# Hybrid trunk on one core: kernel products of four groups into four partition groups of a bank, and layer 0's last input block around the chunk products

**Profile.** How to read it: one execution, slowest core, us unless ns; L and a number is a source line. 1 busy time by engine, 2 the same in 40 slices (tenths; PEclk the granted TensorE clock), 3 DMA queues, 4 the chain that set the end, 5 groups by cost and what they waited for, 6 DMA issues and landing times.

```text
span 1478.5 us, 19582 instructions
## 1 busy us (share of the span) xinstructions
PE 1398.3 (95%) x7079; PEld 1185.0 (80%) x7079; DVE 1170.9 (79%) x1040; ACT 951.4 (64%) x839; POOL 153.4 (10%) x194
## 2 busy tenths in 40 slices
PE   7879899998998799999999999999999999999994
PEld 6757899997787688878888888888888887888883
DVE  5785588445575788998888898889898888889884
ACT  5433534344453677877787787787787777778772
POOL 4921428000300100000000000000000000000001
PEclk9979999999989899999999999999999999999997
DMA  7343587784632899999999999999999999999992
GB/s 279 122 109 116 166 252 247 250 262 149 173 122 71 301 380 388 342 385 397 390 345 394 396 333 396 393 339 395 393 347 385 395 385 349 394 387 349 394 377 102
DMA packets 201216, 449.07 MB, mean 304 GB/s; under 512 B 10224, under 2 KB 33232, under 8 KB 201008
## 3 DMA queue, kind: packets, MB, share of 16 engines
q1 hardware_dynamic: 198320, 441.24, 82.3%
q0 software_dynamic: 2848, 7.21, 2.0%
HBM read 427.85 MB, written 19.40 MB: 303 GB/s over the span
## 4 chain that ended last, share of the span: by engine, by line
PE 86%; DVE 4%; POOL 4%; ACT 3%; DMA 2%; issue 1%; SPq 0%; ACTq 0%; POOLq 0%; DVEq 0%
PE psum L1490 27%; PE psum L1492 27%; PE psum L1491 27%; PE psum L1798 2%; DVE wlo L1322 1%; ACT whi L929 1%; DMA par<-in_params 1%; PE psum L1597 1%; PE psum L1596 1%; PE psum L1479 1%; ACT L929 1%; PE psum L1759 0%; DMA ya<-scratch_rows,row 0%; PE psum L1769 0%; POOL zT L583 0%
## 5 line engine op out<-in xcount | busy, mean ns | idle before, releaser
L1322 DVE TENSOR_TENSOR wlo<-ringM,whi 128x2048 fp32r<-128x2048 f32 x240 | 547.6, 2292 | 87.5 <-ACT whi L929 87.5
L929 ACT ACTIVATE whi<-ringM 128x2048 fp32r<-128x2048 f32 x240 | 458.3, 1915 | 91.3 <-PE psum L1492 91.2
L1490 PE MATMUL psum<-whi,xgh 128*128 128x512 f32 x896 | 354.4, 395 | 6.6 <-DVE wlo L1322 6.6
L1492 PE MATMUL psum<-whi,xgl 128*128 128x512 f32 x896 | 349.4, 390 | 0.0
L1491 PE MATMUL psum<-wlo,xgh 128*128 128x512 f32 x896 | 348.7, 389 | 0.0
L1322 DVE TENSOR_TENSOR wlo<-ringA,whi 128x2048 fp32r<-128x2048 f32 x96 | 219.3, 2290 | 16.6 <-ACT whi L929 16.0
L1003 DVE TENSOR_TENSOR llo<-ringA,lhi 128x1024 fp32r<-128x1024 f32 x122 | 146.2, 1240 | 103.5 <-ACT lhi L782 103.1
L782 ACT ACTIVATE lhi<-ringA 128x1024 fp32r<-128x1024 f32 x122 | 122.5, 1054 | 155.0 <-PE psum L1492 147.3
L1490 PEld LDWEIGHTS psum<-whi,xgh 128*128 128x128 f32 x896 | 168.3, 188 | 42.6 <-DVE wlo L1322 9.6
L1492 PEld LDWEIGHTS psum<-whi,xgl 128*128 128x128 f32 x896 | 168.1, 188 | 36.0
L929 ACT ACTIVATE whi<-ringA 128x2048 fp32r<-128x2048 f32 x96 | 184.0, 1917 | 19.9 <-PE psum L1492 19.9
(11 more groups left out here) (276 smaller groups left out, 1713.9 us busy)
## 6 DMA issues: line engine op xcount, KB each, us to landing
ringM<-in_moe_w_up SPq DMA_DIRECT2D x96, 1024.0 KB, 9.0
ringM<-in_moe_w_down SPq DMA_DIRECT2D x80, 1024.0 KB, 7.9
ringM<-in_moe_w_gate SPq DMA_DIRECT2D x64, 1024.0 KB, 9.0
ringA<-in_moe_w_gate SPq DMA_DIRECT2D x48, 1024.0 KB, 7.7
ringA<-in_moe_w_down SPq DMA_DIRECT2D x32, 1024.0 KB, 8.6
ringA<-in_w_in SPq DMA_DIRECT2D x20, 1024.0 KB, 5.4
ringA<-in_moe_w_up SPq DMA_DIRECT2D x16, 1024.0 KB, 6.4
ringA<-in_ffn_w_gate SPq DMA_DIRECT2D x11, 1024.0 KB, 6.2
```

The source lines that it names most:

```text
L929: s.activation(whi[:, mt % RS, :], ringM[mt % RM], ACT.Copy).then_inc(whi_ready, 1)
L1322: v.tensor_tensor(wlo[:, mt % RS, :], ringM[mt % RM], whi[:, mt % RS, :].bitcast(F32), ALU.subtract).then_inc(wlo_ready, 1)
L1490: m(o, ah, bh, start=start, stop=False, skip_group_check=True)
L1492: return m(o, al, bh, start=False, stop=stop, skip_group_check=True)
```

**Old kernel.**

| what | value |
|---|---|
| time, median of 3 runs | 1478.96 us (1478.89 to 1483.48) |
| the profiled execution, own time / span | 1480.3 us / 1478.5 us |
| PE, DVE, ACT, POOL busy, share of the span | 95%, 79%, 64%, 10% |
| 60 to 80 us: PE, DVE, POOL busy; PE clock | 12.45, 5.75, 18.73 us of 20; 0.89 |
| 80 to 100 us: PE, DVE, POOL busy; PE clock | 15.36, 19.48, 4.04 us of 20; 0.77 |
| 100 to 120 us: PE, DVE, POOL busy; PE clock | 19.53, 14.24, 3.00 us of 20; 0.83 |
| chain that ended last, by engine | PE 86%, DVE 4%, POOL 4%, ACT 3%, DMA 2% |

**Computes.**

```
for layer in range(DEPTH):
    xn = rms_norm(h, norm1_g[layer])
    proj = xn @ w_in[layer]                       # 256 x 1024 @ 1024 x 2304
    qa, ka, va, qr, kr, vr, gr, us = jnp.split(proj, cuts, axis=-1)
    ya = mixer_dilated(qa, ka, va, ...)           # rms_norm and rotary of q and k first
    yr = mixer_retention(qr, kr, vr, gr, ...)
    yc = mixer_ssm(us, ...)
    mixed = jnp.concatenate([ya, yr, yc], axis=-1)
    h = h + mixed @ w_out[layer]
    h = h + (swiglu if layer is even else moe_swiglu)(rms_norm(h, norm2_g[layer]), ...)
...
# mixer_ssm: 16 groups, 16 channels each, 64 complex states
_, _, h_re, h_im = lax.associative_scan(combine, (at_re, at_im, x_re, x_im), axis=1)
y = (jnp.einsum('gcp,bsgp->bsgc', c_re, h_re)
     - jnp.einsum('gcp,bsgp->bsgc', c_im, h_im) + d_skip * uf)
```

**Modification.** The kernel products of one k for all four q go to partitions 0, 32, 64 and 96 of bank 7, and are evicted after the last of them, where before four rounds shared banks 6 and 7 in turn. In layer 0 the two halves of block 3 go behind the chunk products and behind the turned q and k; its two low parts are split right after the q/k sums; the q/k root is computed inside the rotation, ahead of the powers from 8 on; and ScalarE evicts block 3 ahead of `qkT`. Layer 1 keeps its order there.

```diff
@@ -649,7 +649,7 @@
                 g.tensor_scalar(cs, cs, -2.0, 1.0, ALU.mult, ALU.add).then_inc(poles_ready, 1)
                 pool.wait_ge(poles_ready, l + 1)
 
-            def rotation(l):
+            def rotation(l, between=None):
 
                 mag, g1, g2, g3 = pv[:, 0, :], pv[:, 20, :], pv[:, 21, :], pv[:, 22, :]
 
@@ -660,6 +660,8 @@
 
                 tmp = [w[:, k, :, :].rearrange("p a b -> p (a b)") for w in (zT, sgm) for k in range(2)]
                 for n, cnt in ((1, 1), (2, 2), (4, 4), (8, 8), (16, 15)):
+                    if n == 8 and between:
+                        between()
                     powers(g, lk, tmp, cosT, sinT, GROUPS, n, cnt)
                 lk.add(g.tensor_scalar(sinT, sinT, C("sg")[:, 1:2], None, ALU.mult))
                 lk.link(g.tensor_tensor(g2, g1, g1, ALU.mult))
@@ -684,11 +686,15 @@
                 for s in range(CH):
                     src = scr_u.rearrange("(g c) (s k) -> s c g k", c=GC, k=NCH)[CH - 1 - s]
                     pool.dma_start(U[GC * s:GC * (s + 1), :, :], src).then_inc(u_in, 16)
+
+                def qk_root():
+                    pool.wait_ge(ssq_ready, l + 1)
+                    inv_root(st[:, 32:48], st[:, 16:32], 16, 1.0 / HD, EPS, rq_ready)
+
                 if l == 0:
-                    rotation(0)
-
-                pool.wait_ge(ssq_ready, l + 1)
-                inv_root(st[:, 32:48], st[:, 16:32], 16, 1.0 / HD, EPS, rq_ready)
+                    rotation(0, qk_root)
+                else:
+                    qk_root()
 
                 pool.wait_ge(K_raw, 4 * (l + 1))
                 g.tensor_tensor(Kall[0:GC, :, 0, :], Kall[0:GC, :, 0, :], R(l, "dskip", GROUPS, GC)[0:GC],
@@ -828,15 +834,15 @@
                 for q in range(4):
                     act.wait_ge(prepT_ps, 8 * l + 4 + q + 1)
                     s.activation(Kall[0:GC, 4 * q:4 * q + 4, :, :].rearrange("p g a b -> p (g a b)"),
-                                 PB[6 + q % 2][0:GC, :], ACT.Copy).then_inc(K_raw, 1)
-                if l:
-                    blk(l, 2)
+                                 PB[7][32 * q:32 * q + GC, :], ACT.Copy).then_inc(K_raw, 1)
+                blk(l, 2 if l else 3)
 
                 for q in range(2):
                     act.wait_ge(qkT_ps, 4 * l + q + 1)
                     s.activation(qkT[:, 2 * q:2 * q + 2, :].rearrange("p a b -> p (a b)"), PB[2 + q],
                                  ACT.Copy).then_inc(qkT_ready, 1)
-                blk(l, 3)
+                if l:
+                    blk(l, 3)
 
                 for t in range(NT):
                     for hh in range(HEADS):
@@ -1067,6 +1073,9 @@
                 dve.wait_ge(sq_ready, l + 1)
                 v.tensor_reduce(st[:, 16:32].rearrange("p (t h) -> p t h", t=NT), xs[:, :, 0:512].rearrange("p t (h d) -> p t h d", d=HD),
                                 AX_X, ALU.add).then_inc(ssq_ready, 1)
+                if l == 0:
+                    low_l(BASE[l] + 8)
+                    low_l(BASE[l] + 9)
                 dve.wait_ge(rq_ready, l + 1)
                 rs = st[:, 32:48].rearrange("p (t h) -> p t h", t=NT)
                 for t in range(NT):
@@ -1112,7 +1121,8 @@
                 dve.wait_ge(x_sb, l + 1)
                 dve.wait_ge(rot_ready, l + 1)
                 lk.add(v.tensor_tensor(flat(t1), flat(xsb), flat(cosT), ALU.mult))
-                low_l(BASE[l] + 8)
+                if l:
+                    low_l(BASE[l] + 8)
                 dve.wait_ge(perm_ps, 2 * l + 1)
                 lk.add(v.tensor_tensor(flat(t2), PB[7], flat(sinT), ALU.mult))
                 lk.wait()
@@ -1122,7 +1132,8 @@
                     dve.wait_ge(y_out_sp, 8 * CH * l)
                 v.tensor_tensor_scan(flat(G), flat(mg), flat(t1), 0.0, ALU.mult, ALU.add).then_inc(scan_ready, 1)
                 dve.wait_ge(scan_ready, l + 1)
-                low_l(BASE[l] + 9)
+                if l:
+                    low_l(BASE[l] + 9)
 
                 dve.wait_ge(proj_ready, PR + 8)
                 rope(QR, 32, C("cosR", NT, 32), C("sinR", NT, 32),
@@ -1491,10 +1502,10 @@
                 m(o, ah, bl, start=False, stop=False, skip_group_check=True)
                 return m(o, al, bh, start=False, stop=stop, skip_group_check=True)
 
-            def block_of(l, b, idx):
+            def block_of(l, b, idx, khs=(0, 1)):
 
                 b0 = {4: 4, 0: 0, 1: 2, 2: 4, 3: 0}[b]
-                for kh in range(2):
+                for kh in khs:
                     k = BASE[l] + 2 * idx + kh
                     wh, wl = (w.rearrange("p (c n) -> p c n", c=4) for w in came(k))
                     for c in range(4):
@@ -1512,9 +1523,7 @@
                                 col = slice(256 + f * P, 256 + (f + 1) * P)
                                 last = three(PB[6 + f][:, 0:256], wh[:, c, col], wl[:, c, col],
                                              xnh[:, kc, :], xnl[:, kc, :], a_, z_)
-                    if kh == 0:
-                        last.then_inc(tile_used, 1)
-                last.then_inc(tile_used, 1)
+                    last.then_inc(tile_used, 1)
 
             for l in range(2):
                 PR = 12 * l
@@ -1537,19 +1546,16 @@
                         last = tr(PB[6 + q % 2][:, 128 * k:128 * k + 128],
                                   Wpre[:, 4 * q + k, :, :].rearrange("p a b -> p (a b)"), ident)
                     last.then_inc(prepT_ps, 1)
-                for q in range(4):
-                    if q < 2:
-                        pe.wait_ge(prepT_ev, 4 * l + 3 + q)
-                    else:
-                        pe.wait_ge(K_raw, 4 * l + q - 1)
-                    for k in range(4):
+
+                pe.wait_ge(prepT_ev, 4 * l + 4)
+                for k in range(4):
+                    for q in range(4):
                         gq = 4 * q + k
-                        last = m(PB[6 + q % 2][0:GC, 128 * k:128 * k + 128], Bb1[:, gq, :],
+                        last = m(PB[7][32 * q:32 * q + GC, 128 * k:128 * k + 128], Bb1[:, gq, :],
                                  V[:, gq, 0:CH, :].rearrange("p a b -> p (a b)"), start=True, stop=True)
-                    last.then_inc(prepT_ps, 1)
+                last.then_inc(prepT_ps, 4)
 
                 pe.wait_ge(u_in, 16 * CH * (l + 1))
-                pe.wait_ge(K_raw, 4 * l + 3)
                 for gq in range(GROUPS):
                     last = m(PB[6][:, NCH * gq:NCH * (gq + 1)], Wl[:, gq, :], U[:, gq, :],
                              start=True, stop=True)
@@ -1557,6 +1563,9 @@
                 if l:
                     pe.wait_ge(proj_ready, PR + 2)
                     block_of(l, 2, 3)
+                else:
+                    pe.wait_ge(proj_ready, PR + 4)
+                    block_of(l, 3, 4, [0])
 
                 pe.wait_ge(x_sb, l + 1)
                 pe.wait_ge(K_raw, 4 * l + 4)
@@ -1570,11 +1579,14 @@
                                       proj[:, t, col:col + 128], ident)
                     last.then_inc(qkT_ps, 1)
 
+                if l == 0:
+                    block_of(l, 3, 4, [1])
                 pe.wait_ge(qk_ready, 4 * (l + 1))
                 pe.wait_ge(proj_ready, PR + 6)
                 turn_qk(QC, 2)
                 turn_qk(QC + 256, 3)
-                block_of(l, 3, 4)
+                if l:
+                    block_of(l, 3, 4)
                 pe.wait_ge(scan_ready, l + 1)
                 m(PB[6], C("swap"), G.rearrange("p a b -> p (a b)"), start=True, stop=True).then_inc(perm_ps, 1)
 
```

**Outcome.** The edit hardly moved the run time (-0.41%).

The changed kernel takes 1474.41 us (median of 7 runs, 1472.14 to 1478.15) against 1478.96 us (7 runs, 1478.82 to 1483.48). The ratio is 0.9959, with a 95% interval of 0.9946 to 0.9971, which is 6.1 us of 1479; the two medians alone lie 4.55 us apart, a ratio of 0.9969, near the upper end of that interval. The kernel is faster by 0.4%. The profiled execution took 1472.14 us, its span 1470.3 us; the 8.2 us to the span before are more than the change brought, as 1.56 us of them were already there when VectorE began the q/k sums (61.62 us against 63.18), ahead of everything that the change touches. In what follows, layer 0 is therefore measured from the start of those sums.

A forecast was written before the change was run, and what follows sets the result against it. The prediction took layer 0's mixer to be bound by a chain through GpSimd (POOL) and VectorE (DVE), not TensorE's throughput. It subtracted 5.0 us for layer 0 and 1.0 us for layer 1 from 1479.0: 1473.0 us, range 1469.5 to 1477.0.

The forecast's parts named there:

- The chain through GpSimd and VectorE in layer 0: Layer 0 mixer: VectorE idles 14.18 us for GpSimd's power function behind the rotation, TensorE 10.28 us; not TensorE's throughput sets the end.
- GpSimd stretched by the moved subtractions: Layer 0: GpSimd's 128x64 products slow beside the subtractions; root starts near 69.6 instead of 75.33, rotation ends near 86.
- The first y product 5.0 us earlier: Layer 0: Hs ready near 98.4 instead of 102.05, y products start near 98.6 instead of 103.59.
- All behind them moves along: After layer 0's y products: everything shifts earlier; FFN and experts are bound by TensorE, so nothing gives the gain back.
- Layer 1's 1.0 us: Layer 1 kernel products: lose the 0.93 us Kall eviction wait, may overlap in four groups, start 0.5 us later; 1.0 us taken.
- off the path in layer 0: Layer 0 kernel products: their change was forecast to bring nothing there.
- The strongest way to a loss: Layer 0: VectorE starves GpSimd, rotation and Mt transfers end 8 us later; 1481.5 us; slower by over 0.3% given 0.06.
- The other half of that warning: Layer 0: ScalarE evicting block 3 ahead of qkT, with the late rotation, turns the gain into a loss, 1481.5 us.

**Why the prediction was right, and where it was not.**

The kernel was forecast at 1473.0 us, a ratio of 0.9959 to 1479.0, and measured at 1474.41 us with a ratio of 0.9959. The direction and the total held, but the total is in part luck: two terms missed by about as much in opposite directions, 5.0 us forecast and 2.7 us found in layer 0, 1.0 us forecast and 2.9 us found in layer 1. The gain has two causes of about equal size. The kernel products in four partition groups, changed alone, gave a ratio of 0.9972; the new order of layer 0, changed alone, gave 0.9974, and with the q/k root put back in the changed kernel the ratio is 0.9998: the new order is a gain only with the root moved forward.

**The chain through GpSimd and VectorE in layer 0: right.** VectorE waited 14.18 us for one power function that stood behind GpSimd's whole rotation, and TensorE waited behind VectorE for 10.28 us. With the root moved into the rotation the waits became 3.52 and 4.71 us. With the root alone put back, all else as changed, the kernel took 1479.97 us, ratio 0.9998, against 1473.81 us, ratio 0.9960, of the changed kernel on the same chip. So the order of layer 0 is a gain only with the root forward: without it VectorE still waited 12.87 us, and the rest of the order cost about what the kernel products bring. What the root brings with block 3 left in its old place was not run.

**GpSimd stretched by the moved subtractions: right, but only half of it.** Products of 128x64 went from 0.3 to 1.3 us beside them. The root was forecast to start 6.4 us after the q/k sums and started 6.9 us after them; the end of the rotation was forecast 23 us after them and came at 21.0 us. The other direction was left out: VectorE's normalisation and rotary of q and k, now beside the rest of the rotation, took 8.97 us up to the copy of the chunk contributions (`xsb`), where they had taken 5.31 us. The swap product and the second half of the input block behind it waited for that and ran in part at half the clock (granted 0.57 from 80 to 88 us), and the block ended 29.1 us after the sums and not at the forecast 25.8 us.

**The first y product 5.0 us earlier: the size was right, the path was not.** It came 4.5 us earlier, and 5.5 us in a second trace of the same kernel. The forecast had it released by the states across chunks (`Hs`), ready 35.2 us after the sums. They were ready at 33.8 us, but TensorE has the score products ahead of the y products and waited 2.52 us for `qkT` there, so the first y product started at 35.9 us. With `qkT` copied before the tile is split, it started at 33.93 us, right behind `Hs`. That an earlier `Hs` and a later TensorE gave nearly the forecast start was luck.

**"All behind them moves along": this step failed.** The y products took 10.7 us instead of 8.2 us, as the granted clock over them fell from 0.87 to 0.67, so up to the root of retention's group norm layer 0 gained 2.7 us (2.5 us in the second trace) and not 5.0. The new order has TensorE idle twice, 4.71 us ahead of the swap product and 2.52 us ahead of the score products, the latter because ScalarE splits a tile before it copies `qkT`. With useless matmuls in both places the y products took 8.4 us in the one trace, layer 0's stage was 5.4 us shorter than before the change, and the kernel took 1471.89 us, ratio 0.9936 (0.9920 to 0.9953, against 0.9945 to 0.9975). So the low clock over the y products accounts for about the 2.3 us that were missing of the 5.0 us. What brings the low clock is less clear: with the wait for `qkT` cut to 0.64 us by the order of ScalarE alone, the y products still took 10.9 us, and which of the two fillings helped was not run. The forecast, in saying that nothing gives the gain back, looked only at FFN and experts, and not at the stretch right behind.

**Layer 1's 1.0 us: the term was too small.** Its stage became 2.9 us shorter, and 3.05 us with the kernel products changed alone (1477.92 us, ratio 0.9972). The forecast counted one wait of 0.93 us and little for the overlap. In fact the four partition groups ran at 33 ns an instruction instead of 120: 1.07 us for 3.84 us of work, and the waits between rounds went too, 4.66 us from the turn of `Wpre` to the chunk products instead of 7.87 us. That they are off the path in layer 0 was right: changed alone they shortened that stage by 0.13 us. Part of a stage of layer 1 moves with the clock (62.5 to 64.1 us in the six traces with the new products, 65.7 and 67.0 us in the two with the old); the 3.2 us between the turn of `Wpre` and the chunk products, with a granted clock of 1.00 in both kernels, do not.

**The strongest way to a loss,** a rotation starved by VectorE, did not come about, but it was near: with the root late the root's power function started 16.6 us after the sums and not 12.4 us, and the first y product came 1.4 us later than before the change. The other half of that warning, ScalarE's new order ahead of `qkT`, did show, as the 2.52 us of waiting above.

The parts, changed one at a time, gave 0.9972 (products) and 0.9974 (order), which multiply to 0.9946; both together gave 0.9959, with intervals that reach each other. If 0.1% is lost between them, no run here says where. Open is also why the feed-forward part of layer 0, from its norm's root to the next layer's, took 195.9 to 198.4 us in the traces of kernels that do not differ there.

**What to carry to other kernels.**

When one engine waits behind a long job of another of which it needs only a small result, move the small result forward first; work put into the wait may slow the very engine that is waited for, and here it brought nothing until the result had been moved. The two engines slow each other, so price both sides. Small products that write 16 rows of output each can go to four partition groups of one bank and run nearly four at a time, and TensorE then waits once ahead of them, where it had a wait in each of four rounds. When a wait is shortened and another stays, read the granted clock of the stretch behind: here the y products lost 2.5 us of the 4.5 us that their earlier start had brought, and with matmuls that do nothing put ahead they lost 0.2 us, in one trace.

**What the runs showed of the hardware.**

- TensorE ran at half its clock for the whole of a 14 us stretch in which it was busy all the time (the order alone: granted clock 0.50, y products of 128x32 in 13.7 us instead of 8.2; with the root late it was 13.7 us as well), and in the changed kernel with useless matmuls of 512 columns ahead, only from 5.7 us into them.
- The Trainium skill, page "TensorE: Matmul & The Clock Gate", section "What's actually happening", says that activity releases the throttle, and that the same kernel differs from run to run in where it falls. The second the traces bear out: the first y product of the same kernel lies 34.92 and 35.90 us after the sums in two executions, with a granted clock of 0.79 and 0.57 from 18.4 to 26.4 us after them. For the first they are divided: with useless matmuls ahead the low clock came 5.7 us into the y products and not 3.3 us, but in the 14 us stretch TensorE was busy throughout by the profile's count and its clock did not rise. There the measurement decides.
- Four kernel products of 128x128 with 16 stationary columns each, to partitions 0, 32, 64 and 96 of one bank, went at 33 ns an instruction; to one partition group, at 120 ns.
- GpSimd and VectorE slow each other: GpSimd's products of 128x64 took 1.3 us beside VectorE's subtractions of two inputs and 0.31 us beside its reduction of one input; VectorE's work from the normalisation to `xsb` took 8.97 us beside the rotation and 5.31 us without it.
- The power function of GpSimd took 2.9 us for 16 columns, with VectorE idle: as long as nine of its 128x64 products.
